# A hybrid decoder layer on one core: products ahead of the next convolution, an attention head ahead of the triangular inverse, sigmoid by table, and VectorE's fourth tap

## The chip, the cores and the metric

The kernel runs on one core of a Trainium2 chip. Its time is the device time of one execution, in microseconds. Before the change it was 982.12 (median of three runs, 981.13 to 982.5). TensorE (PE in the profile), VectorE (DVE), ScalarE (ACT), GpSimd (POOL) and SyncE (SP, which issues the transfers) run their own programs and meet at semaphores.

## The reference, cut to what matters

One layer works on 256 tokens of 1024 channels: a token mixer, a layer norm, a mixture of 64 experts, a layer norm.

```
proj = x @ w_in        # q_a k_a v_a | q_b k_b v_b z_b | a_b b_b | gate_a gate_b
y_a = softmax(q_a k_a^T / sqrt(128), causal) v_a            # 8 heads of 128
qkv = silu(causal_depthwise_conv(concat(q_b, k_b, v_b), conv_w))    # 4 taps
q, k = l2norm(q) / sqrt(128), l2norm(k)
y_b = gated delta rule over chunks, with T = (I + L)^-1, L strictly lower
y_b = rms_norm(y_b) * norm_w * silu(z_b)
merged = sigmoid(gate_a) * (y_a @ w_branch_a) + sigmoid(gate_b) * (y_b @ w_branch_b)
x1 = LN(alpha * x + merged @ w_out);  out = LN(alpha * x1 + moe(x1))
```

## The kernel before, in words

**Tiles of the projections.** Each 1024x128 block of mixer weights is a tile, in the order of `TILES`: for each of the 8 heads vb, kb, qb (tiles 0 to 23), then z (24 to 31), then qa, ka, va, ga for each head (32 to 63), then per head gb, wo of the head before, wb, wa. SP loads a tile into one of 8 buffers (`load_freed`, L401), as soon as the tile 8 before has been split. ScalarE copies it as its high half `whi` (`split`, L958), and VectorE or GpSimd subtracts to get the low half `wlo` (`split_low`, L1299 and L1250; who does it is in `low_by`, L369). TensorE multiplies 3 x 8 times per tile (`project`, L523): high by high, low by high, high by low. There are four split buffers, so ScalarE splits tile n after tile n-4 has been used.

**Convolution.** For each head the three projections land in banks 0 to 2. ScalarE makes one tap (`tap`, L968), a copy with a scale per channel; VectorE adds the other three (`convolve`, L1331), ScalarE applies silu, TensorE transposes the values and, from keys and queries, makes `key_products` (L580), which VectorE multiplies by decays (`products`, L1345) into N, AT and qd1. VectorE's order for head h: convolve(0,h), split_low, convolve(1,h), products(h-2), convolve(2,h). TensorE's key products of head h-1 need products(h-2), since both use bank 3. TensorE's order is vb, value transposes, kb, key products of the head before, qb.

**Inverse.** When all N are there, SP sends the 16x16 diagonal blocks through memory into `nblk` (L427 to L435), VectorE inverts them in `tblk` by halves of 2, 4, 8 (L1402 to L1424) while TensorE is at the z tiles, SP sends them back into TI and U (L436 to L448), and TensorE, ScalarE and VectorE double the size three times (L619 to L641). GpSimd masks AT (L1272). The scan over two chunks follows (L649 to L672), then the norm of its output (`mean_squares`, L673, and ScalarE's Square, Ln, Exp).

**Attention.** For each head TensorE projects qa, ka, va, makes scores, projects ga and transposes v; the probabilities' transposes and product with v come one head later (L697 to L728). ScalarE's and VectorE's programs have the same loop (L1116, L1482). The gate sigmoid(ga) is Exp(-x) on ScalarE, then an addition and a reciprocal on VectorE (L1500, L1501). In head 0 and head 1 VectorE also does the products of the norm, and ScalarE the high half `szhi` (L1147).

**Merge.** For each head h TensorE projects gb, multiplies wo with the merged block of the head before, and projects wb and wa (L746 to L768); ScalarE and VectorE make the gate, the merged block and its halves `mhi` and `mlo` (L1152, L1522). The experts' weights follow, 3 MB for each of 64 experts.

Of the kernel before, what the change touches and what calls it, by code (L numbers as in the profile page):

```python
# [7 lines left out]
F32 = mybir.dt.float32  # L8
# [7 lines left out]
P = 128  # L16
# [105 lines left out]
def build(nc, ctx, x, w_in, dn_conv_w, dn_a_log, dn_dt_bias, dn_norm_w, w_branch_a, w_branch_b, w_out, ln1_g, ln1_b,  # L122
# [41 lines left out]
    nblk = at("nblk", [P, 16, 16], place["v_act"])  # L164
    tblk = at("tblk", [P, 16, 16], place["nblk"])
    ublk = at("ublk", [P, 16, 16], place["tblk"])
    mid = at("mid", [P, 8, 8], place["ublk"])
    spare = at("spare", [P, 512], place["mid"])
# [12 lines left out]
    assert place["spare"] <= SMALL  # L181
# [39 lines left out]
    TI = at("TI", [P, TT, H, P], place["U"])  # L221
    R = at("R", [P, H, DH], place["AT"])
# [36 lines left out]
    tap_done, conv_step, conv_done, act_done = sem("tap_done"), sem("conv_step"), sem("conv_done"), sem("act_done")  # L259
# [8 lines left out]
    scan_mm, scan_act, scan_vec = sem("scan_mm"), sem("scan_act"), sem("scan_vec")  # L268
    rms_act, rms_sum, rms_vec, rms_mm = sem("rms_act"), sem("rms_sum"), sem("rms_vec"), sem("rms_mm")
# [113 lines left out]
    GROWS = 3  # L383
# [6 lines left out]
    def _(sp):  # L390
# [34 lines left out]
        for n in range(8, NTILES):  # L425
# [10 lines left out]
            if n == Z_TILES + 12:  # L436
# [69 lines left out]
    def _(pe):  # L506
# [50 lines left out]
        pe.wait_ge(const_set, 7)  # L557
# [57 lines left out]

        def group(t, g, q):
            return t[:, g // 2, 4 * (g % 2) + q]

        for j in range(GROWS):  # L619
# [36 lines left out]
        pe.wait_ge(at_set, 1)  # L656
# [16 lines left out]
        def mean_squares(n):  # L673

            pe.wait_ge(rms_sum, n + 1)
            mm(bank[4 + n][:], ones[:], osq[:, 2 * n:2 * n + 2].rearrange("p a t -> p (a t)"),
               start=True, stop=True).then_inc(rms_mm, 1)


        def prob_turn(h):  # L680

            pe.wait_ge(att_vec, h * 9 + 7)
            for n in range(3):
                last = tr(bank[5][:, n * P:(n + 1) * P], prob[:, n], ident)
            last.then_inc(p_turned, 1)

        def prob_value(h):

            pe.wait_ge(probT_set, h + 1)
            pe.wait_ge(v_set, h + 1)  # L690
            if h > 0:
                pe.wait_ge(yalo_set, h)
            mm(bank[6][:, 0:P], v_nat[:, 0], probT[:, 0], start=True, stop=True)
            mm(bank[6][:, P:T], v_nat[:, 0], probT[:, 1], start=True, stop=False)
            mm(bank[6][:, P:T], v_nat[:, 1], probT[:, 2], start=False, stop=True).then_inc(pv_done, 1)

        for h in range(H):  # L697
            if h > 0:
                pe.wait_ge(qk_set, h * 2)
            project("qa", h, bank[0])  # L700
            if h == 0:
                for n in range(4):
                    mean_squares(n)
            else:
                prob_turn(h - 1)
            project("ka", h, bank[1])
            if h == 0:
                pe.wait_ge(scan_vec, 12)
            else:
                pe.wait_ge(vT_set, h)  # L710
            project("va", h, bank[2])
            if h == 0:
                pe.wait_ge(rms_act, 8)
            else:
                prob_value(h - 1)
            pe.wait_ge(qk_set, h * 2 + 2)
            if h > 0:
                pe.wait_ge(att_vec, h * 9 - 8)
            mm(bank[4][:, 0:P], qkT[:, 0, 0:P], qkT[:, 1, 0:P], start=True, stop=True)
            mm(bank[4][:, P:3 * P], qkT[:, 0, P:T], qkT[:, 1, :], start=True, stop=True).then_inc(score_done, 1)  # L720
            if h > 0:
                pe.wait_ge(ga_set, h)

            project("ga", h, bank[3])
            pe.wait_ge(vT_set, h + 1)
            for t in range(TT):
                last = tr(bank[7][:, t * P:(t + 1) * P], vT[:, t * P:(t + 1) * P], ident)
            last.then_inc(vT_turned, 1)  # L728
# [17 lines left out]
        for h in range(H):  # L746
# [3 lines left out]
            if h == 0:  # L750
                prob_turn(H - 1)
                pe.wait_ge(szlo_set, 4)
            else:
                if h < H - 1:
                    split_in(number["wo", h - 1])
                    pe.wait_ge(mlo_set, h)
                    project_out(h - 1, 0)
                    project_out(h - 1, 1).then_inc(proj_done, 1)
                pe.wait_ge(mer_vec, h * 5)
# [186 lines left out]
    def _(act):  # L946
# [21 lines left out]
        def tap(k, h):  # L968

            act.wait_ge(proj_done, 3 * h + k + 1)  # L970
            channel = (16, 8, 0)[k] + 72 + h
            A(acc[:, k], bank[k][:, 0:T], ACT.Copy, scale=conv_w[:, channel:channel + 1]).then_inc(tap_done, 1)  # L972

# [24 lines left out]
        act.wait_ge(conv_w_set, 1)  # L998
# [10 lines left out]
        tap(0, 0)  # L1009
        split(4)  # L1010
        tap(1, 0)
# [17 lines left out]
        tap(2, 0)  # L1029
        split(6)  # L1030
        silu(2, 0)
        for h in range(1, H):
            tap(0, h)
# [3 lines left out]
            tap(1, h)  # L1037
# [3 lines left out]
            tap(2, h)  # L1041
# [23 lines left out]
        A(rk[:], rk[:], ACT.Exp, scale=-0.5).then_inc(rk_set, 1)  # L1065

# [38 lines left out]
        def prob_out(h):  # L1105
            if h > 0:
                act.wait_ge(pv_done, h)
            act.wait_ge(p_turned, h + 1)
            A(probT[:].rearrange("p a c -> p (a c)"), bank[5][:, 0:3 * P], ACT.Copy).then_inc(probT_set, 1)

        def value_out(h):
            act.wait_ge(pv_done, h + 1)
            A(row(yahi, h), bank[6][:, 0:T], ACT.Copy).then_inc(yahi_set, 1)

        nc.scalar.preload_act_table_set("exp_and_others")
        for h in range(H):  # L1116
            first = ATT_TILES + 4 * h
            for n in range(2):
                split(first + n + 4)
                act.wait_ge(proj_done, first + n + 1)  # L1120
                if n == 0 and h > 0:
                    act.wait_ge(score_done, h)
                A(qkT[:, n], bank[n][:, 0:T], ACT.Copy).then_inc(qk_set, 1)
            if h > 0:
                prob_out(h - 1)
            split(first + 6)
            act.wait_ge(proj_done, first + 3)
            if h > 0:
                act.wait_ge(vT_turned, h)
            A(vT[:], bank[2][:, 0:T], ACT.Copy).then_inc(vT_set, 1)  # L1130
            if h > 0:
                value_out(h - 1)
            act.wait_ge(att_vec, h * 9 + 4)
            A(prob[:, 0], score[:, 0], ACT.Exp, bias=smx[:, 2:3], accum_out=smx[:, 4:5]).then_inc(exp_set, 1)
            A(prob[:, 1:3].rearrange("p a c -> p (a c)"), score[:, 1:3].rearrange("p a c -> p (a c)"), ACT.Exp,
              bias=smx[:, 3:4], accum_out=smx[:, 5:6]).then_inc(exp_set, 1)
            split(first + 7)
            act.wait_ge(proj_done, first + 4)
            if h > 0:
                act.wait_ge(att_vec, h * 9)  # L1140
# [11 lines left out]
        for h in range(H):  # L1152
# [7 lines left out]
            for m in range(n, number["wa", h] + 1):  # L1160
                split(m + 4)
# [557 lines left out]
```

## Time and profile before

| | us |
|---|---|
| median of three runs | 982.12 |
| the profiled execution | 982.57 |
| its span, first to last instruction | 980.8 |
| PE busy | 893.4 (91%) |
| DVE busy | 398.1 (41%) |
| ACT busy | 324.3 (33%) |
| POOL busy | 135.1 (14%) |

The span is what the trace holds; the 1.8 us around it belong to the execution's time. Busy time is a mean over stretches with different limits, so it is to be read by stretch. `PEclk` in a table is the share of full speed that TensorE's clock was granted, where 1.00 is 2.4 GHz and 0.50 is 1.2 GHz. In a timeline the brackets give the idle time of the engine before the instruction, and what ended it.

### The profile page before, as it was taken

To read this page: it belongs to the slowest core of one execution; us is meant where nothing else is said; L and a number is where in the kernel's file an instruction comes from. 1 tells how busy PE (TensorE), PEld (TensorE's weight loads), DVE (VectorE), ACT (ScalarE), POOL (GpSimd) and SP (SyncE) were. 2 spreads that over 40 slices of the span, in tenths; PEclk is the share of its full clock that TensorE was granted. 3 is DMA by queue.
4 is the path that set the end of the run, shared out by engine and by line. 5 is a ranking of instruction groups with operands and counts; after the bars stand their busy time and mean duration, and the time that the engine had idled before them with its cause. 6 is when DMAs were issued, how large, how long until landed. Compare 5 with 4: busy or idle time off the path is not lost.

```text
span 980.8 us, 14147 instructions
## 1 busy us (share of the span) xinstructions
PE 893.4 (91%) x5436; PEld 619.3 (63%) x5436; DVE 398.1 (41%) x728; ACT 324.3 (33%) x616; POOL 135.1 (14%) x63
## 2 busy tenths in 40 slices
PE   6857668699999988899899999999999999999994
PEld 6857568698999988887655454544544544545542
DVE  4554546944966674446322122222222212222215
ACT  4833434345555443335212121222222212212212
POOL 2422311400343333330000000000000000000000
PEclk9978889899999999999999999999999999999997
DMA  9842423504555795546589999999999999999961
GB/s 256 209 118 65 108 65 72 112 1 130 150 151 153 233 308 155 157 146 252 223 315 376 413 382 386 386 422 422 422 422 422 422 422 421 422 422 422 422 252 44
DMA packets 134287, 261.86 MB, mean 267 GB/s; under 512 B 14080, under 2 KB 106976, under 8 KB 109664
## 3 DMA queue, kind: packets, MB, share of 16 engines
q1 hardware_dynamic: 134240, 261.21, 72.3%
q8 instruction: 33, 0.54, 0.2%
q14 instruction: 14, 0.11, 0.0%
HBM read 259.74 MB, written 1.44 MB: 266 GB/s over the span
## 4 chain that ended last, share of the span: by engine, by line
PE 78%; DVE 13%; ACT 4%; issue 3%; SPq 1%; DMA 1%; ACTq 0%; DVEq 0%
PE bank L860 22%; PE bank L519 20%; PE bank L899 12%; PE bank L831 7%; PE bank L839 6%; DVE acc L1338 2%; DVE wlo L1303 1%; PE bank L588 1%; DVE rk L1348 1%; ACT whi L965 1%; PE bank L633 1%; PE bank L628 1%; PE bank L871 1%; PE bank L876 1%; PE bank L783 1%
## 5 line engine op out<-in xcount | busy, mean ns | idle before, releaser
L860 PE MATMUL bank<-ring,xg 128*64 128x512 f32 x1024 | 225.3, 592 | 0.0
L519 PE MATMUL bank<-xhi,whi 128*128 128x256 f32 x576 | 172.1, 299 | 6.7 <-DVE wlo L1303 6.7
L519 PE MATMUL bank<-xlo,whi 128*128 128x256 f32 x576 | 166.4, 289 | 0.0
L519 PE MATMUL bank<-xhi,wlo 128*128 128x256 f32 x576 | 166.0, 288 | 0.0
L860 PEld LDWEIGHTS bank<-ring,xg 128*64 128x64 f32 x1024 | 74.4, 137 | 144.8 <-issue 144.7
L1254 POOL TENSOR_TENSOR wlo<-mixw,whi 128x1024 fp32r<-128x1024 f32 x50 | 121.1, 2422 | 279.5 <-ACT whi L965 279.5
L965 ACT ACTIVATE whi<-mixw 128x1024 fp32r<-128x1024 f32 x96 | 101.3, 1056 | 88.8 <-PE bank L519 86.6
L519 PEld LDWEIGHTS bank<-xhi,whi 128*128 128x128 f32 x576 | 114.8, 199 | 7.6 <-issue 7.3
L899 PE MATMUL bank<-ring,hidT 128*64 128x512 f32 x512 | 116.9, 598 | 1.3 <-issue 1.3
L519 PEld LDWEIGHTS bank<-xlo,whi 128*128 128x128 f32 x576 | 114.3, 199 | 0.5 <-issue 0.2
L519 PEld LDWEIGHTS bank<-xhi,wlo 128*128 128x128 f32 x576 | 114.0, 198 | 0.0
L1667 DVE SCALAR_TENSOR_TENSOR yr<-bank,wslot,yr 128x512 fp32r<-128x512 f32 x64 | 45.1, 746 | 168.9 <-ACT yr L1234 168.9
L1234 ACT ACTIVATE yr<-bank,wslot 128x512 fp32r<-128x512 f32 x64 | 40.5, 684 | 143.5 <-PE bank L899 143.5
L831 PEld LDWEIGHTS bank<-pick,x1r 128*128 128x128 f32 x544 | 68.9, 190 | 28.1 <-issue 27.8
L1648 DVE TENSOR_TENSOR hid<-gact,bank 128x256 f32<-128x256 f32 x32 | 19.9, 623 | 163.8 <-ACT gact L1226 163.8
L1303 DVE TENSOR_TENSOR wlo<-mixw,whi 128x1024 fp32r<-128x1024 f32 x46 | 66.4, 1450 | 45.9 <-ACT whi L965 45.9
L831 PE MATMUL bank<-pick,x1r 128*128 128x256 f32 x544 | 81.8, 294 | 1.9 <-DVE pick L1632 1.8
L839 PE MATMUL bank<-yr,drop 128*128 128x512 f32 x264 | 76.2, 412 | 2.3 <-DVE yr L1667 2.3
L899 PEld LDWEIGHTS bank<-ring,hidT 128*64 128x64 f32 x512 | 34.3, 136 | 69.0 <-issue 69.0
L1226 ACT ACTIVATE gact<-bank 128x256 f32<-128x256 f32 x32 | 12.3, 385 | 178.2 <-PE bank L860 178.2
L1338 DVE SCALAR_TENSOR_TENSOR acc<-bank,conv_w,acc 128x255 f32<-128x255 f32 (+2 forms) x72 | 34.7, 481 | 62.6 <-ACT acc L972 60.9
L1213 ACT ACTIVATE xg<-bank 128x512 f32<-128x512 f32 x68 | 40.7, 598 | 46.1 <-PE bank L831 46.1
(278 smaller groups left out, 995.4 us busy)
## 6 DMA issues: line engine op xcount, KB each, us to landing
ring<-in_w_gate_e SPq DMA_DIRECT2D x64, 1024.0 KB, 9.9
ring<-in_w_up_e SPq DMA_DIRECT2D x64, 1024.0 KB, 11.9
ring<-in_w_down_e SPq DMA_DIRECT2D x64, 1024.0 KB, 11.5
mixw<-in_w_in SPq DMA_DIRECT2D x72, 512.0 KB, 4.1
mixw<-in_w_branch_b SPq DMA_DIRECT2D x8, 512.0 KB, 4.0
mixw<-in_w_branch_a SPq DMA_DIRECT2D x8, 512.0 KB, 5.0
mixw<-in_w_out SPq DMA_DIRECT2D x8, 512.0 KB, 3.8
x_nat<-in_x SPq DMA_DIRECT2D x2, 512.0 KB, 4.5
```

The costliest lines, as they stand in the source:

```text
L519: last = mm(dst, left[l], right[r], start=start and n == 0, stop=stop and n == 2, skip_group_check=True)
L831: last = mm(into[:, c2 * 256:(c2 + 1) * 256], x1r[:, n // 2, n % 2, k], pick[:, n // 2], start=(n == 0), stop=(n == 3))
L839: last = mm(bank[4 + 2 * t + s][:], drop[:, b, t * P:(t + 1) * P], yr[:, half, s * 512:(s + 1) * 512], start=False, stop=False, skip_group ...
L860: last = mm(bank[0][64 * a:64 * a + 64, :], tokens[:, k, 64 * a:64 * a + 64], ring[:, slot + 3 * a:slot + 3 * a + 2, k * FE:(k + 1) * FE], ...
L899: last = mm(bank[1 + s][64 * a:64 * a + 64, :], hidT[:, f, 64 * a:64 * a + 64], ring[:, slot + 3 * a + 2, f * D + s * 512:f * D + (s + 1) ...
L965: A(whi[:, n % 4].rearrange("p k c -> p (k c)"), mix(n).rearrange("p k c -> p (k c)"), ACT.Copy).then_inc(whi_set, 1)
L1213: A(xg[buffer][:, :, 2 * step:2 * step + 2].rearrange("p a k s -> p k a s"), source[:].rearrange("p (k a s) -> p k a s", k=2, a=2), ACT.Co ...
L1234: A(yr[:, 0, s * 512:(s + 1) * 512], bank[1 + s][:], ACT.Copy, scale=wslot[:, b:b + 1]).then_inc(yhi_set, 1)
L1254: nc.gpsimd.tensor_tensor(wlo[:, n % 4], mix(n), whi[:, n % 4].bitcast(F32), ALU.subtract).then_inc(wlo_set[POOLE], 1)
L1303: v.tensor_tensor(wlo[:, n % 4], mix(n), whi[:, n % 4].bitcast(F32), ALU.subtract).then_inc(wlo_set[VEC], 1)
L1338: step = v.scalar_tensor_tensor(acc[:, k, d:T], bank[k][:, 0:T - d], tap(3 - d), acc[:, k, d:T], ALU.mult, ALU.add)
L1667: v.scalar_tensor_tensor(yr[:, 1, part], bank[1 + s][:], wslot[:, b:b + 1], yr[:, 0, part].bitcast(F32), ALU.mult, ALU.subtract).then_inc( ...
```

## The change

- VectorE makes all four taps: the first by `tensor_scalar` out of the bank; ScalarE's `tap` goes. VectorE's wait for ScalarE's tap becomes one for the projection and one for the silu of the head before, which read the same part of `acc`.
- `products(h - 2)` stands ahead of `convolve(0, h)`.
- Head 0 of attention runs, on all three engines, ahead of the three doublings of the inverse. `nblk`, `tblk`, `ublk`, `mid` and `spare` move to other places of memory for it. SP's transfers of the inverted blocks are issued behind load 39 instead of load 36. The norm's pieces move one head on.
- The low halves of tiles 30, 31, 32 and 34 are placed inside VectorE's block inverses instead of behind them; VectorE instead of GpSimd masks AT.
- sigmoid(ga) is a copy in each head and four Sigmoid activations ahead of the merge; sigmoid(gb) is one Sigmoid activation. VectorE's additions and reciprocals go. A load of the sigmoid table comes in, that of `exp_and_others` goes.
- In the merge ScalarE and VectorE split the tile behind wa after the merged block and not before.

```diff
@@ VectorE, convolution
-            dve.wait_ge(tap_done, 3 * h + k + 1)
+            dve.wait_ge(proj_done, 3 * h + k + 1)
+            if h > 0:
+                dve.wait_ge(act_done, 3 * h - 2 + k)
+            c_steps.then(v.tensor_scalar(acc[:, k], bank[k][:, 0:T], tap(3), None, ALU.mult))
...
         for h in range(1, H):
+            if h > 1:
+                products(h - 2)
             convolve(0, h)
             split_low(3 * h + 4)
             convolve(1, h)
-            if h > 1:
-                products(h - 2)
             convolve(2, h)
@@ VectorE, blocks
         split_low(Z_TILES + 5)
+        split_low(Z_TILES + 6)
...
+        split_low(Z_TILES + 7)
...
+            if b > 2:
+                split_low(Z_TILES + 6 + b // 2)
...
-        split_low(Z_TILES + 6)
-        split_low(Z_TILES + 7)
-        split_low(Z_TILES + 8)
-        split_low(Z_TILES + 10)
+        for g in range(4):
+            v.tensor_tensor(heads(AT, g), heads(AT, g), upper, ALU.mult).then_inc(at_set, 1)
...
+        attend(0)
@@ TensorE
+        pe.wait_ge(conv_done, 3 * H)
+        attend(0)
...
+        pe.wait_ge(att_vec, 1)
+        pe.wait_ge(ga_set, 1)
+        pe.wait_ge(v_set, 1)
         for j in range(GROWS):
...
-        for h in range(H):
+        for h in range(1, H):
+            attend(h)
@@ SP
-            if n == Z_TILES + 12:
+            if n == ATT_TILES + 7:
@@ ScalarE
-        nc.scalar.preload_act_table_set("exp_and_others")
...
-            A(gtmp[:, 0], bank[3][:, 0:T], ACT.Exp, scale=-1.0).then_inc(ga_set, 1)
+            A(row(sga, h), bank[3][:, 0:T], ACT.Copy).then_inc(ga_set, 1)
...
+        nc.scalar.preload_act_table_set("sigmoid_and_others")
+        act.wait_ge(ga_set, H)
+        for n in range(4):
+            A(pair(sga, n), pair(sga, n), ACT.Sigmoid).then_inc(sga_set, 1)
         for h in range(H):
             n = number["gb", h]
-            for m in range(n, number["wa", h] + 1):
+            for m in range(n, number["wb", h] + 1):
                 split(m + 4)
+                if m == n:
+                    act.wait_ge(proj_done, n + 1)
+                    if h > 0:
+                        act.wait_ge(mer_vec, MERGE_VEC * h)
+                    A(gtmp[:, 0], bank[0][:, 0:T], ACT.Sigmoid).then_inc(gb_set, 1)
+            act.wait_ge(mer_vec, MERGE_VEC * (h + 1))
             A(mhi[:, h % 2], merged[:], ACT.Copy).then_inc(mhi_set, 1)
+            split(number["wa", h] + 4)
```

## Rows read from the trace of the kernel before

**Rows 1.** Table of stretches: length, busy PE PEld DVE ACT POOL, clock, DMA share, GB/s

```profile
48.00:142.00 94.00, 59.88 (x401) 56.72 (x402) 49.36 (x102) 36.46 (x84) 26.07 (x11) 0.83 0.35 95
...
500.00:900.00 400.00, 399.33 (x2028) 193.44 (x2028) 94.01 (x186) 85.14 (x159) 0.00 (x0) 1.00 0.99 408
```

**Rows 2.** Timeline of TensorE, first heads: start, us, operation

```profile
34.42 0.36 PE L519 MATMUL bank<-xhi,whi 128*128 128x256 f32 x1
...
44.35 0.36 PE L519 MATMUL bank<-xhi,whi 128*128 128x256 f32 x1
```

**Rows 3.** Waits from 60 to 140 us: in total, times, longest

```profile
PE bank L588 <- DVE qd L1358: 22.7, 4, 5.7
```

**Rows 4.** Chain that ended last, one head: start, us, what

```profile
101.60 0.48 ACT acc L972
...
107.25 2.05 PE bank L588 x4
```

**Rows 5.** Timeline of VectorE, one head, and 253 us

```profile
100.46 1.22 DVE L1303 TENSOR_TENSOR wlo<-mixw,whi 128x1024 fp32r<-128x1024 f32 x1
...
102.11 1.52 DVE L1338 SCALAR_TENSOR_TENSOR acc<-bank,conv_w,acc 128x255 f32<-128x255 f32 x3 [0.43 <-ACT acc L972]
...
103.54 1.92 DVE L1348 TENSOR_SCALAR rk<-ssq 128x2 f32<-128x2 f32 x1
...
253.29 3.41 DVE L1303 TENSOR_TENSOR wlo<-mixw,whi 128x1024 fp32r<-128x1024 f32 x1
```

**Rows 6.** Timeline of GpSimd, same stretches

```profile
103.10 2.34 POOL L1254 TENSOR_TENSOR wlo<-mixw,whi 128x1024 fp32r<-128x1024 f32 x1 [3.56 <-ACT whi L965]
...
253.00 2.61 POOL L1254 TENSOR_TENSOR wlo<-mixw,whi 128x1024 fp32r<-128x1024 f32 x1 [3.91 <-ACT whi L965]
```

**Rows 7.** Timeline of VectorE, from the last product to the inverted blocks

```profile
158.92 0.28 DVE L1358 TENSOR_TENSOR qd<-qk,qd 128x128 f32<-128x128 f32 x1
...
166.92 0.18 DVE L1406 COPY tblk<-nblk 128x8 f32<-128x8 f32 x1 [1.76 <-DMA nblk<-n]
...
176.17 0.38 DVE L1424 COPY ublk<-tblk 128x256 f32<-128x256 f32 x1
```

**Rows 8.** Timeline of TensorE, z tile 6, the inverse's start, head transposes

```profile
177.83 0.55 PE L519 MATMUL bank<-xhi,whi 128*128 128x256 f32 x1 [6.10 <-DVE wlo L1303]
...
187.15 3.03 PE L628 MATMUL bank<-U,LM 128*128 128x128 f32 x25 [0.72 <-DMA U<-u]
...
245.30 0.38 PE L727 MATMUL bank<-const,vT 128*128 128x128 f32 x2
...
258.68 0.38 PE L727 MATMUL bank<-const,vT 128*128 128x128 f32 x2
```

**Rows 9.** Chain that ended last, scan to merge

```profile
228.45 2.87 PE bank L519 x24
...
231.32 3.45 PE bank L676 x8
...
276.84 0.22 PE bank L727 x2
...
360.12 8.74 PE bank L519 x60
...
373.10 8.76 PE bank L519 x60
```

**Rows 10.** Timeline of VectorE, head 1's gate

```profile
260.62 2.33 DVE L1500 TENSOR_SCALAR gtmp<-gtmp 128x256 f32<-128x256 f32 x1 [0.46 <-ACT gtmp L1141]
```

**Rows 11.** Timeline of ScalarE: key squares, table load and split, high half

```profile
92.30 0.28 ACT L992 ACTIVATE spare<-bank 128x128 f32<-128x128 f32 x1 [5.68 <-PE bank L594]
...
237.72 1.28 ACT L1115 ACT_TABLE_LOAD   x1
...
239.01 1.06 ACT L965 ACTIVATE whi<-mixw 128x1024 fp32r<-128x1024 f32 x1
...
265.33 2.62 ACT L1147 ACTIVATE szhi<-szT 128x512 fp32r<-128x512 f32 x4 [4.48 <-DVE szT L1510]
```

More of the change, by code:

```diff
@@ L221, in build @@
     TI = at("TI", [P, TT, H, P], place["U"])
+    nblk = at("nblk", [P, 16, 16], place["szT"])
+    tblk = at("tblk", [P, 16, 16], place["nblk"])
+    ublk = at("ublk", [P, 16, 16], place["tblk"])
+    mid = at("mid", [P, 8, 8], place["ublk"])
+    assert place["mid"] <= place["szT"] + 4096
+    spare = at("spare", [P, 512], place["LM"])
     R = at("R", [P, H, DH], place["AT"])
@@ L613, in _, with mean_squares, prob_turn, prob_value @@
                 key_products(H - 1)
+        def mean_squares(n):
+            pe.wait_ge(rms_sum, n + 1)
+            mm(bank[4 + n][:], ones[:], osq[:, 2 * n:2 * n + 2].rearrange("p a t -> p (a t)"),
+               start=True, stop=True).then_inc(rms_mm, 1)
+        def prob_turn(h):
+            pe.wait_ge(att_vec, ATT_VEC * (h + 1))
+            for n in range(3):
+                last = tr(bank[5][:, n * P:(n + 1) * P], prob[:, n], ident)
+            last.then_inc(p_turned, 1)
+        def prob_value(h):
+            pe.wait_ge(probT_set, h + 1)
+            pe.wait_ge(v_set, h + 1)
+            if h > 0:
+                pe.wait_ge(yalo_set, h)
+            mm(bank[6][:, 0:P], v_nat[:, 0], probT[:, 0], start=True, stop=True)
+            mm(bank[6][:, P:T], v_nat[:, 0], probT[:, 1], start=True, stop=False)
+            mm(bank[6][:, P:T], v_nat[:, 1], probT[:, 2], start=False, stop=True).then_inc(pv_done, 1)
@@ new lines, in attend @@
+        def attend(h):
+            if h > 0:
+                pe.wait_ge(qk_set, h * 2)
+            project("qa", h, bank[0])
+            if h == 1:
+                for n in range(4):
+                    mean_squares(n)
+                pe.wait_ge(rms_act, 8)
+            if h > 0:
+                prob_turn(h - 1)
+            project("ka", h, bank[1])
+            if h > 0:
+                pe.wait_ge(vT_set, h)
+            project("va", h, bank[2])
+            if h > 0:
+                prob_value(h - 1)
+            pe.wait_ge(qk_set, h * 2 + 2)
+            if h > 0:
+                pe.wait_ge(att_vec, ATT_VEC * (h - 1) + 1)
+            else:
+                pe.wait_ge(kd_set, H)
+            mm(bank[4][:, 0:P], qkT[:, 0, 0:P], qkT[:, 1, 0:P], start=True, stop=True)
+            mm(bank[4][:, P:3 * P], qkT[:, 0, P:T], qkT[:, 1, :], start=True, stop=True).then_inc(score_done, 1)
+            if h > 0:
+                pe.wait_ge(ga_set, h)
+            else:
+                pe.wait_ge(pair_set, 5 * H)
+            project("ga", h, bank[3])
+            pe.wait_ge(vT_set, h + 1)
+            if h == 0:
+                pe.wait_ge(z_set, H)
+            for t in range(TT):
+                last = tr(bank[7][:, t * P:(t + 1) * P], vT[:, t * P:(t + 1) * P], ident)
+            last.then_inc(vT_turned, 1)
@@ L1028, in _ @@
         silu(1, 0)
-        tap(2, 0)
         split(6)
@@ L1116, in _ @@
[L1116 to L1140, printed above, removed]
-            A(gtmp[:, 0], bank[3][:, 0:T], ACT.Exp, scale=-1.0).then_inc(ga_set, 1)
-            act.wait_ge(vT_turned, h + 1)
-            A(v_nat[:].rearrange("p t c -> p (t c)"), bank[7][:, 0:T], ACT.Copy).then_inc(v_set, 1)
-            if h == 1:
-                for n in range(4):
-                    act.wait_ge(rms_vec, n + 5)
-                    A(pair(szhi, n), pair(szT, n), ACT.Copy).then_inc(szhi_set, 1)
```

222 lines of the change are left out of this document (92 added, 130 removed).

## The prediction, made before the changed kernel was run

> **What bounds the kernel now.** I read the page's chain by line, then the table by stretches, then one period of each stretch in the chain and the engines' timelines. The expert stretch (the second of [rows 1]) has TensorE busy throughout at full clock and the transfers at 0.99: it starts when the mixer is done and can only shift. The mixer, up to 452 us, isn't so full. From 48 to 142 us TensorE is busy 59.9 of 94 us, at a mean clock of 0.83 [rows 1]: in this stretch a head of value, key and query projections takes some 17.5 us, where the same work without a stall took 44.35 - 34.42 = 9.9 us [rows 2]. The wait is 5.7 us per head, for VectorE's products [rows 3]. The chain shows the loop: the copy that makes the first tap (0.48), three more taps, the small products, then the key products, at 2.05 us, twice what they take at full clock [rows 4]. VectorE and TensorE take turns because products(h-2) stands behind convolve(1,h), which needs this head's kb. One product instruction of 128x2 takes 1.92 us: it ends at 105.46, with GpSimd's `wlo` (105.44); a low half of VectorE's that met one took 3.41 instead of 1.22 and ended 1.1 behind it [rows 5, 6]. So both a 128x2 operation and one with two SBUF inputs wait for a running `wlo`. From 142 to 187 us the 16x16 inverses on VectorE hold back the low halves of the last z tiles (6.1 us wait, then half clock) [rows 7, 8]. After the scan TensorE's first three heads are stretched [rows 8, 9]; each merge head has a chain that ends behind ScalarE's and VectorE's split [rows 9].
>
> **The sum, part by part.** I follow the time of landmarks in the profiled execution (span 980.8, whole 982.57, 0.45 above the median of the three timed runs).
>
> *Order and taps in the convolution.* VectorE's convolution becomes one tap more. No row has a one-input VectorE operation of 256 columns out of PSUM with a per-partition factor; ScalarE's tap was 0.48 [rows 4], a 255-column step is 0.51 from start to start (1.52 for three) [rows 5]. Bounds for the tap: 0.3 and 0.52; I take 0.47, so 2.0 per convolution. Below 0 is excluded, as it is added work. Steady state, zero at the end of convolve(1,h-1): convolve(2,h-1) to 2.05. Meanwhile ScalarE does silu (0.32), the key squares (the first 0.28 of 0.9) and a split (1.06) [rows 11], and GpSimd's `wlo` runs from 2.4 to 4.75 (2.34 [rows 6]). products(h-2) starts at 2.05, 0.3 before GpSimd, so its first instruction costs 0.2 instead of 1.92; the next six end at 3.6 (all but the first were 1.8 from 105.46 to the key products at 107.25, start included); the last, with two SBUF inputs, waits for GpSimd: 4.95. convolve(0,h) to 6.95, split_low (1.22) to 8.15, convolve(1,h) to 10.2. TensorE's own 9.9 fits beside it, so the period is 10.2 and VectorE's, with TensorE idle 0.3 per head and at full clock. The first tap in the set-up lies on the chain to ScalarE's distances: +0.45. Then kb 2 starts at 44.8, qb 2 ends at 52.0 (2.9 + 1.2 + 2.9 later, with starts between), its convolution at 54.0, that of qb 7 five periods on at 105.0. products(6) to 108.0, key products 1.2, squares 1.0, products(7) 1.8: 112.1, against 159.2 [rows 7]. **-47.1.** ScalarE's 24 taps (24 x 0.48) were on the path only here and are in this. If products(h-2) comes 0.3 us later each time, it stands behind GpSimd from 2.05 to 4.75 and the period is 11.8: at most 6 x 1.6 = +9.6.
>
> *Inverses, with head 0 as cover.* The round trip to `nblk` (166.92 - 159.2 = 7.7) and the block chain (176.55 - 166.92 = 9.6) [rows 7] stay. z1 to z7 end at 109.5 + 7 x 2.9 [rows 9] = 129.7 at full clock. VectorE, from 112.1: splits 29, 30, the level masks (2.5) and split 31 wait for z tiles and end at 121.4; the chain with two splits in it (9.6 + 2.4 + memset 0.4) would end at 133.8. But now GpSimd's low halves 33, 35 and 37 (each some 1.1 us behind a projection) fall into the chain, 2.4 us each, where it was idle before; each can hold a two-input instruction for some 2. I take +5: 139. Bounds: 0 (133.8) and +7. From `ublk` to the inverse's first product it was 187.15 - 176.55 = 10.6 [rows 7, 8], nearly all SP issuing and landing, unchanged: 149.7. TensorE covers with head 0: four tiles and scores, 129.7 to 142.3, then idles 7.4. After an idle of 5.7 the key products ran at half speed [rows 3, 4], so I add 2.6 of clock. Without it the inverse is 0.9 shorter (its first round waited for a table load and the v scaling, now done earlier). Queue by queue: VectorE's four A masks (2.5), moved from GpSimd, and head 0's steps end near 149.5, before the first product; ScalarE's head 0 ends near 148; SP's loads 34 to 39 go ahead of the t16 transfers and land by 127, load 40 is issued after them, as before. New waits: TensorE, ahead of the inverse and all behind it, waits for `att_vec` 1 (143), `ga_set` 1 and `v_set` 1 (148), 1.7 before the blocks; from there each us of ScalarE's costs one. ScalarE's head 0 waits for all products (112) behind z7 (130): nothing. VectorE's tap waits for the silu of the head before, some 5 us old: nothing. At the inverse -37.4, at its end **-35.7** (a giving back of 11.4 from the -47.1).
>
> *Scan to head 2.* The scan is unchanged. It ended at 228.45; head 1's transposes came at 258.68, 30.2 later, with heads 0 and 1 between [rows 8, 9]. Now only head 1: qa1 2.9, mean squares 3.5 [rows 9], a wait of 0.9 for ScalarE's logarithms (as before: bank 5 is read), prob turn 0.3, ka and va 5.8, prob value 0.65, scores 0.65, ga 2.9: 17.7. **-12.5.** The 1.28 us table load stood in ScalarE's queue [rows 11]; the next user is now hidden behind ka1. By the Trainium skill, *ScalarE: Activation LUTs*, What ACT_TABLE_LOAD costs, a switch is about 2.66 us, load and drain. Here the split starts 1.29 after the load began; the measured price decides, and by the page the load removed and the one added in the merge would each be 1.4 dearer, the second showing as about +1.
>
> *Head 2.* Heads are 13.38 apart (258.68 - 245.30), this one was 18.16 (276.84 - 258.68) [rows 8, 9]: ScalarE stood at `szhi` for VectorE's `szT`, which stood behind add and reciprocal of the gate, 4.1 us, the add 2.33 of it [rows 10, 11]. Both are gone and the step starts 13.4 into the head; `szhi` ends at 16.8, probT at 20, wanted at 22.4. **-4.8.** Later heads stay at 13.4: VectorE's saving there is worth nothing.
>
> *Merge.* ScalarE now loads the sigmoid table and does four 512-column sigmoids (1.28 + 4 x 0.65, by `szhi` [rows 11]: 3.9) before split 68. First mlo: value_out at 7.2, sigmoids to 11.0, splits, gate and merge to 15.4; it was 16.1: -0.7. Then each period was 13.0 = 8.75 of TensorE and 4.25 of chain with one gb tile (2.9) under it [rows 9]. With the two splits (1.06 and 1.22) behind the merge the chain is 4.25 - 2.28 = 2.0 and lies under gb's 2.9; period 8.75 + 2.9 = 11.65. Six times 1.37: **-8.2.** The moved split of `wa` starts 2 later and has 8 us of room.
>
> Sum: 35.7 + 12.5 + 4.8 + 0.7 + 8.2 = 61.9. 982.6 - 61.9 = 920.7; I say 920.5.
>
> **Rivals.**
>
> A, the locks bite more: products behind GpSimd in every head (+9.6) and, in the block chain, +2: 932. For it: the 128x2 instruction waited 1.7 in each full head of before. Against: order changed by 0.3 us in its favour.
>
> B, the cover fits: the chain meets little of GpSimd (-5), TensorE idles 2.4, no clock is lost (-2.6): 913. For it: VectorE's instructions of the chain are short; against: two have two SBUF inputs in every group of four, and 2.3 us of GpSimd holds one whatever its length.
>
> C, the taps collide, slower than before: VectorE's new tap waits for GpSimd's `wlo` as the 128x2 instruction did. 24 taps x 2.34 = 56 gives 977; with the products, which the same wait holds (+9.6), 986. It decides from a wait of 2.6 us per tap on. For it: that instruction too had a single input. Against: the three steps that began at 102.11, their first source in PSUM, ran their 1.52 although GpSimd began at 103.10 [rows 5, 6]. In the Trainium skill, *SBUF — State Buffer*, Who interferes with whom, scalar ops can enter the two-port mode and block on GpSimd, which speaks for C; *VectorE: DVE Perf Modes*, Why PSUM operands drop a tier, takes PSUM sources out of it. No row shows this form, so C keeps a chance.
>
> D, the cover does nothing: head 0's wait for its gates holds the inverse by as much as it hides (+12.5): 933. Against: ScalarE and VectorE end head 0 near 149, as the blocks land.
>
> **Chances.** Forecast (916 to 927) 0.50, A 0.20, B 0.20, D 0.07, C 0.03 of which 0.02 slower. Range 905 to 935: from B with a convolution at TensorE's own rate (-2) and a shorter set-up, to A and D with some over. This kernel's runs tell 0.2% (2 us) from nothing: faster 0.97, same 0.01, slower 0.02.
>
> **What would show it.** PEclk 1.0 from 48 to 105 us; key products 10.2 apart and each 1.03, not 2.05; the first product instruction 0.2 and not 1.9 (A: 2 or more); the tap 0.47; the last product at 112; the inverse at 150 with TensorE idle 7 ahead of it; 17.7 from the scan's end to head 1's transposes; merge period 11.65. Wrong if a tap lasts over 1 us, if the tiles' loads come late in the shorter head (three tiles in 10.2), or if the expert stretch takes another time than before (the 528.8 us from 452 to the end).

## The result, and the profile after

The changed kernel takes 927.03 us (median of four runs, 924.12 to 928.07), the one before took 982.31 beside it (981.13 to 985.12): a ratio of 0.943, 95% interval 0.940 to 0.946. The forecast was 920.5, its range 905 to 935; 927.03 lies just outside the narrower band of 916 to 927 that had half of the chances. The profiled execution took 928.07 us with a span of 926.3, which is 54.5 less than before; the landmarks below are from it.

First the page of the changed kernel, its busy shares and TensorE's granted clock by slices of the span:

```profile
PE 880.8 (95%) x5436; PEld 611.6 (66%) x5436; DVE 369.5 (40%) x724; ACT 314.7 (34%) x596; POOL 131.5 (14%) x62
...
PEclk9999997999999999999999999999999999999997
```

TensorE's busy time is 12.6 us shorter with as many instructions; the time at half clock that is gone explains at least part of it. The seventh digit is still a 7: TensorE's idle time ahead of the inverse and the inverse's start lie there. Then the table of stretches of the changed kernel, columns as in [rows 1]:

```profile
48.00:110.00 62.00, 59.11 (x469) 57.26 (x467) 59.45 (x126) 30.91 (x78) 26.88 (x12) 1.00 0.54 145
...
392.00:920.00 528.00, 517.31 (x2625) 259.99 (x2623) 142.25 (x301) 119.83 (x219) 2.27 (x2) 0.99 0.90 372
```

Against [rows 1], TensorE is busy 59 of 62 us in the heads of the convolution, at full clock, where it was 60 of 94 at 0.83. VectorE is now the fuller one, 59.45 of 62: the two took turns before and run beside each other now. By landmarks, in us of the span, with my forecast beside:

| stretch | change forecast | change measured |
|---|---|---|
| start to last product (159.2, now 116.1) | -47.1 | -43.1 |
| last product to the inverse's first product (155.2) | +9.7 | +11.1 |
| from there to the scan's end (198.0) | +1.7 | +1.5 |
| scan's end to head 1's transposes (215.4) | -12.5 | -12.8 |
| head 2 | -4.8 | -4.6 |
| heads 3 to 7 | 0 | +0.5 |
| head 7's transposes to the first `mlo` (312.6) | -0.7 | +0.5 |
| merge, to the first statistics of the norm (392.1) | -8.2 | -8.8 |
| the rest, to the end | 0 | +1.2 |
| sum | -61.9 | -54.5 |

The line of the rest is no finding: that stretch is the same in all kernels here, and its length in their profiled executions is anywhere from 532.1 to 534.3 us (533.0 before, 534.2 now). Head 2 was 18.00 before and not 18.16: the prediction took one end from the chain (276.84) and the other from the timeline, which has head 2's transposes at 276.68.

**One head of the convolution.** VectorE's timeline of the changed kernel, start, length, operation: the first head's first product instruction, then a head whose `nbk` step waited and one whose step didn't:

```profile
45.48 1.67 DVE L1357 TENSOR_SCALAR rk<-ssq 128x2 f32<-128x2 f32 x1
...
66.61 0.16 DVE L1357 TENSOR_SCALAR rk<-ssq 128x2 f32<-128x2 f32 x1
...
67.00 2.41 DVE L1359 SCALAR_TENSOR_TENSOR nbk<-beta,rk 128x2 f32<-128x2 f32 x1
...
75.59 0.47 DVE L1345 TENSOR_SCALAR acc<-bank,conv_w 128x256 f32<-128x256 f32 x1
...
77.93 0.16 DVE L1359 SCALAR_TENSOR_TENSOR nbk<-beta,rk 128x2 f32<-128x2 f32 x1
...
79.05 1.47 DVE L1367 TENSOR_TENSOR qd<-qk,qd 128x128 f32<-128x128 f32 x1
```

and GpSimd's, of the same stretch:

```profile
44.73 2.40 POOL L1264 TENSOR_TENSOR wlo<-mixw,whi 128x1024 fp32r<-128x1024 f32 x1 [1.57 <-ACT whi L978]
...
66.99 2.40 POOL L1264 TENSOR_TENSOR wlo<-mixw,whi 128x1024 fp32r<-128x1024 f32 x1 [0.93 <-ACT whi L978]
74.58 2.42 POOL L1264 TENSOR_TENSOR wlo<-mixw,whi 128x1024 fp32r<-128x1024 f32 x1 [5.19 <-ACT whi L978]
77.92 2.44 POOL L1264 TENSOR_TENSOR wlo<-mixw,whi 128x1024 fp32r<-128x1024 f32 x1 [0.92 <-ACT whi L978]
```

I call it the lock below that an instruction of VectorE's waits until a running instruction of GpSimd's ends. The first product instruction is 0.16, as forecast, in all heads but the first, where a `wlo` that had begun at 44.73 made it 1.67. The tap is 0.47 although GpSimd's `wlo` of 74.58 runs over it. But two instructions behind the first comes `nbk`, whose two inputs both lie in SBUF. At 67.00 it met a `wlo` that had begun at 66.99 and took 2.41 for a multiplication of 128x2. At 77.93 the `wlo` had begun at 77.92, and it took 0.16: the two are in a dead heat, and the trace's hundredths don't tell who won. When `nbk` gets by, `qd` waits instead (1.47 instead of 0.28). From products to products the heads are therefore 10.19, 10.94, 10.92, 9.87, 10.92 and 10.94 apart, where I had forecast 10.2 for all. Which heads meet the lock is not fixed by the program: e5_head0_after_scan and e8_old_gate, described below, run the same convolution, and there `nbk` waited in two heads and not in four, and the last product came at 114.6 and 115.3 and not at 116.1.

**The block chain.** VectorE's timeline of the changed kernel, its long instructions only:

```profile
130.93 3.33 DVE L1309 TENSOR_TENSOR wlo<-mixw,whi 128x1024 fp32r<-128x1024 f32 x1
...
137.55 3.27 DVE L1427 TENSOR_TENSOR spare<-nblk,tblk 128x512 f32<-128x512 f32 x1
...
143.50 1.75 DVE L1437 COPY ublk<-tblk 128x256 f32<-128x256 f32 x1
```

and GpSimd's:

```profile
130.78 2.40 POOL L1264 TENSOR_TENSOR wlo<-mixw,whi 128x1024 fp32r<-128x1024 f32 x1 [12.76 <-ACT whi L978]
136.54 3.36 POOL L1264 TENSOR_TENSOR wlo<-mixw,whi 128x1024 fp32r<-128x1024 f32 x1 [3.36 <-ACT whi L978]
142.30 2.71 POOL L1264 TENSOR_TENSOR wlo<-mixw,whi 128x1024 fp32r<-128x1024 f32 x1 [2.40 <-ACT whi L978]
```

Each of the three `wlo` holds one instruction of the chain: 2.1, 2.2 and 1.4 us more than the same instruction takes alone (1.22 here; 1.08 and 0.39 in the experiment e6_chain_free below), 5.7 together where I took 5. Then TensorE, from its timeline of the changed kernel:

```profile
155.24 5.03 PE L695 MATMUL bank<-U,LM 128*128 128x128 f32 x22 [7.55 <-DMA U<-u]
```

It has run out of head 0 and idles 7.55 us (7.4 forecast). The chain of the changed kernel gives what the idle costs behind it, the first stage of the inverse and the same stage one doubling on:

```profile
155.24 6.76 PE bank L695 x32
...
167.32 3.57 PE bank L695 x32
```

So 3.2 us of half clock (2.6 forecast).

**Ahead of the merge.** ScalarE, VectorE and GpSimd in the timeline of the changed kernel:

```profile
303.72 1.28 ACT L1158 ACT_TABLE_LOAD   x1
305.01 2.19 ACT L1161 ACTIVATE sga<-sga 128x512 f32<-128x512 f32 x4
...
309.44 2.39 POOL L1264 TENSOR_TENSOR wlo<-mixw,whi 128x1024 fp32r<-128x1024 f32 x1 [9.42 <-ACT whi L978]
```

and the chain there:

```profile
310.18 1.96 DVE merged L1548
```

The sigmoids begin 1.29 us behind the start of the load. `merged` (two SBUF inputs) starts under a `wlo` of GpSimd's and takes 1.96, where it takes 0.42 in the last merge head, beside no `wlo`. After it TensorE is never idle until the last merge head; the chain shows it as one piece:

```profile
313.17 75.69 PE bank L520 x558
```

### The profile page after: what moved, and what is told of

It is laid out like the page before. It is cut to its first block, busy times and chain, and to the rows that moved or that the text cites. A ratio compares the mean times of both kernels' runs of the same rounds, so it can differ in the third digit from the quotient of the medians.

```text
span 926.3 us, 14143 instructions
## 1 busy us (share of the span) xinstructions
PE 880.8 (95%) x5436; PEld 611.6 (66%) x5436; DVE 369.5 (40%) x724; ACT 314.7 (34%) x596; POOL 131.5 (14%) x62
## 4 chain that ended last, share of the span: by engine, by line
PE 81%; DVE 12%; issue 2%; ACT 2%; SPq 1%; DMA 1%; DVEq 0%; ACTq 0%
PE bank L873 24%; PE bank L520 20%; PE bank L912 12%; PE bank L844 8%; PE bank L852 7%; DVE acc L1347 3%; PE bank L695 2%; DVE wlo L1309 1%; PE bank L700 1%; DVE nbk L1359 1%; DVE acc L1345 1%; PE bank L884 1%; PE bank L889 1%; PE bank L796 1%; PE bank L836 1%
## 5 line engine op out<-in xcount | busy, mean ns | idle before, releaser
L520 PE MATMUL bank<-xhi,whi 128*128 128x256 f32 x576 | 168.5, 292 | 0.4 <-ACT gtmp L1170 0.4
L520 PE MATMUL bank<-xlo,whi 128*128 128x256 f32 x576 | 164.4, 285 | 0.0
L520 PEld LDWEIGHTS bank<-xhi,whi 128*128 128x128 f32 x576 | 111.7, 194 | 0.8 <-ACT gtmp L1170 0.6
L520 PEld LDWEIGHTS bank<-xlo,whi 128*128 128x128 f32 x576 | 111.8, 194 | 0.2
L520 PEld LDWEIGHTS bank<-xhi,wlo 128*128 128x128 f32 x576 | 111.9, 194 | 0.0
L1309 DVE TENSOR_TENSOR wlo<-mixw,whi 128x1024 fp32r<-128x1024 f32 x46 | 59.5, 1293 | 50.9 <-ACT whi L978 50.9
L852 PEld LDWEIGHTS bank<-yr,drop 128*128 128x128 f32 x264 | 46.1, 193 | 9.5 <-DVE yr L1677 3.2
```

The costliest lines, as they stand in the source:

```text
L520: last = mm(dst, left[l], right[r], start=start and n == 0, stop=stop and n == 2, skip_group_check=True)
L852: last = mm(bank[4 + 2 * t + s][:], drop[:, b, t * P:(t + 1) * P], yr[:, half, s * 512:(s + 1) * 512], start=False, stop=False, skip_group ...
L1309: v.tensor_tensor(wlo[:, n % 4], mix(n), whi[:, n % 4].bitcast(F32), ALU.subtract).then_inc(wlo_set[VEC], 1)
```

## The experiments

Twelve kernels were compared, the changed one and eleven more; ratios are to the kernel before, with 95% intervals, and 1% is 9.8 us. Unless said otherwise an edit is to the changed kernel. The changed kernel's 927.0 is the number to hold the medians against.

### The tap back to ScalarE

```diff
@@ ScalarE
+            act.wait_ge(proj_done, 3 * h + k + 1)
+            A(acc[:, k], bank[k][:, 0:T], ACT.Copy, scale=...).then_inc(tap_done, 1)
@@ VectorE
-            c_steps.then(v.tensor_scalar(acc[:, k], bank[k][:, 0:T], tap(3), None, ALU.mult))
+            dve.wait_ge(tap_done, 3 * h + k + 1)
```

> The change, with the first tap back on ScalarE. My theory (VectorE's queue and the waits behind GpSimd set the head, the place of the tap hardly counts): ScalarE makes tap 2 only behind the silu and the key squares of tap 1's head, so VectorE starts convolve(2) 1.7 us late and saves 3 x 0.5; the head takes 11.2 us instead of 10.9: 929, between 927 and 932. Rival (the fourth tap on VectorE is worth its 0.48 per convolution, 24 of them): 938 or more. Second rival (VectorE is the bound and is relieved of 1.5 per head): 918.

929.9 us (0.9465, 0.9446 to 0.9485), as expected: 2.9 more than the changed kernel, with intervals that just overlap, so the place of the tap is worth little, some 3 us. The way there is worth seeing. VectorE and GpSimd, from this kernel's timelines:

```profile
88.70 1.99 DVE L1367 TENSOR_SCALAR rk<-ssq 128x2 f32<-128x2 f32 x1
...
88.26 2.41 POOL L1277 TENSOR_TENSOR wlo<-mixw,whi 128x1024 fp32r<-128x1024 f32 x1 [0.73 <-ACT whi L978]
```

With less work in each convolution on VectorE the products start 0.44 us behind GpSimd instead of 0.4 ahead of it; the lock takes `rk` in every head, and the period is 10.99.

### The order of the products undone

```diff
-            if h > 1:
-                products(h - 2)
             convolve(0, h)
             split_low(3 * h + 4)
             convolve(1, h)
+            if h > 1:
+                products(h - 2)
             convolve(2, h)
```

> The change, with products(h-2) back behind convolve(1,h). Theory (the order is worth nearly all of the convolution stretch): the head goes back to 17.4 us with key products at half clock, six heads x 6.7 = +40: 967. Rival (the taps or the covered head 0 carry a good part of it): 945 or less.

963.97 us (0.9816, 0.9796 to 0.9837): the order alone carries 37 of the 55 us (40 expected). Its timeline has what [rows 3] and [rows 4] had, the wait and the half-speed key products:

```profile
88.68 2.05 PE L589 MATMUL bank<-qk 128*128 128x256 f32 x4 [5.39 <-DVE qd L1367]
```

### `nbk` without a second SBUF tensor

Two `tensor_scalar` of 128x1, with `beta` as the factor per partition:

```diff
-            p_steps.then(v.scalar_tensor_tensor(nbk[:, :, h], beta[:, :, h], -1.0, rk2[:, :, h], ALU.mult, ALU.mult))
+            for t in range(TT):
+                v.tensor_scalar(nbk[:, t, h:h + 1], rk2[:, t, h:h + 1], beta[:, t, h:h + 1], -1.0, ALU.mult, ALU.mult)
```

> The change, with the small product nbk made by two instructions of 128x1 with a factor per partition, one SBUF tensor input each, in place of one with two. Theory (in the long heads of 10.93 us that instruction loses 2.2 us behind GpSimd's low half, because it has two SBUF inputs): it takes 0.17 in every head, the head takes 10.2, the last product comes 3 us earlier: 924. Rival (any VectorE instruction at that place waits, whatever its inputs): no change, 927, and 128x1 instructions of 2.4 us in the trace.

920.7 us (0.9377, 0.9359 to 0.9395), 6.3 less, where I expected 3. The step, in this kernel's VectorE timeline and GpSimd's, ends in a third of a microsecond although GpSimd began 0.01 before it:

```profile
76.23 0.34 DVE L1360 TENSOR_SCALAR nbk<-rk,beta 128x1 f32<-128x1 f32 x2
...
76.22 2.41 POOL L1264 TENSOR_TENSOR wlo<-mixw,whi 128x1024 fp32r<-128x1024 f32 x1 [0.92 <-ACT whi L978]
```

The heads are 9.83 apart and bound by TensorE, the last product comes at 112.4 (112.1 in the forecast) and the inverse starts at 150.3, 5.0 earlier. This shows that `nbk` held the long heads. That 112.4 is so near the forecast is partly chance: the first head's `rk` still waits (1.67), which the forecast didn't have, and the heads are 0.4 shorter than its 10.2. The 1.3 us beyond the landmark are within the scatter of the expert stretch.

### All of `qd` in one instruction at the end, on top of e3_nbk_one_input

```diff
-            v.tensor_tensor(qd1[:, h], qk[:, 0, h, P:T], qd1[:, h], ALU.mult).then_inc(pair_set, 1)
...
+        v.tensor_tensor(qd1[:], qk[:, 0, :, P:T], qd1[:], ALU.mult).then_inc(qd_set, 1)
```

> As the one before, and the product of the queries with qd1, which has two SBUF inputs too, is made once for all heads behind the level masks instead of in each head. Theory (VectorE is then below TensorE's 9.95 us per head): head 9.95, last product 5 to 6 us earlier than in the change, 1.2 us given back by the one large product: 922. Rival (VectorE's own work without waits is the bound already): head 10.2, 924.

923.27 us (0.9395, 0.9376 to 0.9415): near the number, but not by the reason given. Taking `qd` out of each head moved the next head's products into GpSimd's instruction, every second time, as VectorE's and GpSimd's timelines of this kernel show:

```profile
75.18 0.16 DVE L1360 TENSOR_SCALAR rk<-ssq 128x2 f32<-128x2 f32 x1
84.56 2.09 DVE L1360 TENSOR_SCALAR rk<-ssq 128x2 f32<-128x2 f32 x1
95.14 0.16 DVE L1360 TENSOR_SCALAR rk<-ssq 128x2 f32<-128x2 f32 x1
...
84.22 2.40 POOL L1267 TENSOR_TENSOR wlo<-mixw,whi 128x1024 fp32r<-128x1024 f32 x1 [0.94 <-ACT whi L980]
```

The heads are then 9.4 and 10.6 apart by turns, instead of 9.83. And the large `qd` (1.22) stood ahead of the block chain. The same work in fewer instructions is 2.6 us slower than e3_nbk_one_input by the medians; the intervals overlap, so the sign is likely and not certain.

### Head 0 behind the scan

```diff
@@ TensorE, ScalarE, VectorE
-        attend(0)
         (the inverse and the scan)
+        attend(0)
```

> The change, with attention head 0 back behind the scan on all three engines (ahead of the norm's squares); the rest stays. Theory (head 0 lay in the time of the blocks' transfers, which is otherwise idle): 13.4 us of head 0 come back on the path, and some 4 are won since fewer of GpSimd's low halves meet the block chain: 936. Rival D of the prediction (the cover hides nothing): 927 or less.

939.91 us (0.9572, 0.9543 to 0.9601): the cover is worth 12.9; I had expected 9. TensorE's timeline of this kernel:

```profile
152.48 6.57 PE L694 MATMUL bank<-U,LM 128*128 128x128 f32 x32 [19.41 <-DMA U<-u]
```

TensorE idles 19.4 us instead of 7.6, and the inverse starts 2.8 earlier than with the cover. But 1.6 of that had come by the last product (114.6 instead of 116.1), since `nbk` waited in two heads and not in four, which this edit doesn't touch. Some 1.2 are left, in these two traces, as what the cover costs the chain.

### The block chain free of GpSimd, on top of e3_nbk_one_input

Low halves 33 and 35 go to VectorE, and GpSimd waits for the inverted blocks before 37.

```diff
-        return VEC if n < ATT_TILES else n % 2
+        return VEC if n < ATT_TILES + 4 else n % 2
...
+            if n == ATT_TILES + 4:
+                pool.wait_ge(t16_set, 2)
```

> On top of the kernel with nbk of one input (920.7): VectorE makes the low halves of tiles 33 to 35 too, 33 inside the block chain, 34 and 35 behind it, and GpSimd waits with tile 37 until the blocks are inverted, so that none of GpSimd's low halves meets the chain. Theory (5.8 us of the chain's 18 are waits behind GpSimd, 1 low half is moved behind it, and TensorE's idle time ahead of the inverse falls from 8 to 3 us): chain about 13 us, no half clock in the inverse's first products (-2.5): 913. Rival (the low halves that VectorE takes on hold up the chain or TensorE by as much): 920.

918.11 us (0.9354, 0.9334 to 0.9374), a miss: 2.6 less than e3_nbk_one_input, with intervals that overlap, where I had expected 7.7. The chain did what it should: 12.0 us instead of 17.7, with no instruction that waits (VectorE's timeline of this kernel):

```profile
129.04 1.08 DVE L1434 TENSOR_TENSOR spare<-nblk,tblk 128x512 f32<-128x512 f32 x1
...
132.76 0.39 DVE L1444 COPY ublk<-tblk 128x256 f32<-128x256 f32 x1
```

But of the 6.7 us by which the last copy ended earlier 4.9 were left at the inverse (145.39 instead of 150.28), and 0.9 of them had come by the last product, ahead of the chain. TensorE still idled there and its first stage ran at half clock (0.50 from 145 to 149 us), where I had expected none. The chain of this kernel shows where:

```profile
132.75 2.84 DMA t<-tblk
...
135.68 0.32 SPq L448
...
142.67 0.44 SPq L448
...
143.16 2.10 DMA U<-u
```

Once VectorE is out of the way, the transfer of `tblk` to memory is what counts, which was hidden under the wait of `ublk`; then SP issues the way back, one transfer each 0.49 us from 135.7 to 143.1. That queue, not a compute engine, is the longest piece between the last block and the inverse.

### The merge's splits alone, in the kernel before

```diff
-            for m in range(n, number["wa", h] + 1):
+            for m in range(n, number["wb", h] + 1):
                 split(m + 4)
...
             A(mhi[:, h % 2], merged[:], ACT.Copy).then_inc(mhi_set, 1)
+            split(number["wa", h] + 4)
```

> The kernel before, with one part of the change alone: in the merge, ScalarE and VectorE split the tile behind wa after the merged block. Theory (the two splits, 2.3 us, stood in the chain between wa and mlo, where TensorE had one gb tile of 2.9 us): merge period from 13.0 to 11.4 or 11.65, six or seven times: 973. Rival (the gates' additions and reciprocals on VectorE set the period, and only the sigmoid table frees it): 980 or more.

971.11 us (0.9889, 0.9863 to 0.9916). The period is 11.38 instead of 13.0 and the merge 8.8 us shorter (973 expected). The part works alone as it does in the whole.

### The old sigmoid of gate a

```diff
-            A(row(sga, h), bank[3][:, 0:T], ACT.Copy).then_inc(ga_set, 1)
+            A(gtmp[:, 0], bank[3][:, 0:T], ACT.Exp, scale=-1.0).then_inc(ga_set, 1)
...
+            a_steps.then(v.tensor_scalar(gtmp[:, 0], gtmp[:, 0], 1.0, None, ALU.add))
+            a_steps.did(v.reciprocal(row(sga, h), gtmp[:, 0]))
```

> The change, with sigmoid(ga) made as before: Exp on ScalarE in each head, an addition and a reciprocal on VectorE; no Sigmoid activations ahead of the merge (the gate of gb stays a Sigmoid). Theory (VectorE's 4.1 us put szT and with it ScalarE's high half late, in one head, and are hidden in all others): that head takes some 18 us instead of 13.4, +4.8, and the merge starts 2.6 earlier: 929. Rival (the gate costs in every head): 940 or more.

926.44 us (0.9435, 0.9411 to 0.9458): no difference that can be told, where I had expected +2. In its trace the last product came 0.8 earlier than in the changed kernel's, by the lock's luck. Both effects of the gate are there all the same. The head with the `szT` step takes 16.54 instead of 13.85 (18 expected), since TensorE waits for ScalarE (the waits of this kernel, in total, times, longest):

```profile
PE bank L637 <- ACT probT L1071: 2.9, 1, 2.9
```

and the first `mlo` comes 14.4 behind head 7's transposes instead of 16.5. A gain of 2.7 is paid back as 2.1 ahead of the merge.

### No lock left

On top of e6_chain_free: `qd` in one instruction, placed ahead of the z splits, where VectorE waits for TensorE anyway, and the other 128x2 step as two of 128x1.

```diff
-            p_steps.then(v.tensor_scalar(rk2[:, :, h], ssq[:, :, h], L2_EPS, None, ALU.add))
+            p_steps.did(v.tensor_scalar(rk2[:, 0, h:h + 1], ssq[:, 0, h:h + 1], L2_EPS, None, ALU.add))
+            p_steps.then(v.tensor_scalar(rk2[:, 1, h:h + 1], ssq[:, 1, h:h + 1], L2_EPS, None, ALU.add))
```

> The kernel with the free chain (918.1), and in the convolution stretch nothing on VectorE that was seen waiting for GpSimd: the first product instruction (one input, 128x2) becomes two of 128x1, and the query product of all heads is made once, ahead of split 29, where VectorE idles for z tiles. Theory (what waits is an instruction that reads through both of VectorE's input paths: two SBUF tensors, or one SBUF tensor of an even count): no instruction of the products is longer than 0.4 us, also the first head's (2.1 before), head period 9.83 by TensorE, last product at 109.5 instead of 111.2: 916.5. Rival (any one-input instruction that starts beside a running low half waits, as the 128x2 did): 128x1 instructions of 2 us in every second head, 919.

915.13 us (0.9322, 0.9309 to 0.9335), as expected, and 11.9 less than the changed kernel. VectorE's timeline, and GpSimd's beside it:

```profile
94.35 0.14 DVE L1362 TENSOR_SCALAR rk<-ssq 128x1 f32<-128x1 f32 x1
94.41 0.14 DVE L1363 TENSOR_SCALAR rk<-ssq 128x1 f32<-128x1 f32 x1
94.58 0.17 DVE L1364 RECIPROCAL rk<-rk 128x2 f32<-128x2 f32 x1
94.79 0.34 DVE L1366 TENSOR_SCALAR nbk<-rk,beta 128x1 f32<-128x1 f32 x2
...
93.59 2.41 POOL L1267 TENSOR_TENSOR wlo<-mixw,whi 128x1024 fp32r<-128x1024 f32 x1 [1.03 <-ACT whi L980]
```

The products now begin in the middle of GpSimd's instruction and none of them waits. The reciprocal between the two steps didn't either (94.58, 0.17), although it has 128x2 in and out: an even count alone doesn't make an instruction wait. In the Trainium skill, *SBUF — State Buffer*, Who interferes with whom, an instruction with one SBUF input outside the two-port modes stays clear of GpSimd, and *VectorE: DVE Perf Modes*, What auto-detection actually checks, lets an instruction with a single source into such a mode where the outermost sizes of source and destination are both even or equal. The trace agrees for the 128x2 `tensor_scalar` (1.99 and 2.09 beside a `wlo`). The 128x1 step has equal sizes, and yet it took 0.14: there the measurement decides. TensorE is busy 57.00 of 57 us in the table of stretches:

```profile
48.00:105.00 57.00, 57.00 (x460) 56.07 (x459) 47.72 (x125) 32.47 (x77) 27.95 (x12) 1.00 0.58 157
```

### The idle time filled, with eight products and with four

On top of e9_no_two_port_waits: products whose result nobody reads, ahead of the inverse. In e11 the 8 is a 4.

```diff
+        for _ in range(8):
+            mm(bank[5][:], ident, const[:, CONST["levels"][0]:CONST["levels"][0] + 512], start=True, stop=True)
```

> As the one before, and TensorE makes eight products of 128x512 that nobody reads, after head 0's value transposes, where it otherwise waits some 4.4 us for the inverted blocks. Theory (the inverse's first products ran at half clock because TensorE had stood idle): these eight take 3.5 us, the first stage of the inverse takes 3.6 instead of 6.05: 914. Rival (the clock falls for another reason, or the extra products end later than the blocks come): no gain or up to +1: 916.5 to 917.5.

> As e10, with four unread 128x512 products ahead of the inverse instead of eight (their results are overwritten; the layer's result stays). In e10 the eight ran from 140.5 to 147.6 us and the inverse began behind them, at full clock; in e9 the blocks were there at 144.2. Theory (what is lost there is the half clock alone, and eight products were simply too long): the four end near 144.1, the inverse begins at 144.2 to 144.5 at a granted clock of 1.00, its first stage takes 3.7 us instead of 6.8, and the end is 2.5 to 3 us earlier than e9: 912.4. Rival (the stage's length is given back behind it, as ScalarE and VectorE between the doublings or the scan set the end): inverse end as in e9 and e10, 915.

Eight: 916.04 us (0.9332, 0.9319 to 0.9345), a miss: I had priced the eight at 3.5 us, and they took 6.9. Four: 913.71 (0.9309, 0.9293 to 0.9324), the lowest median of all, between the theory's 912.4 and the rival's 915. The chain with eight:

```profile
140.92 6.87 PE bank L687 x16
147.79 3.57 PE bank L700 x32
```

with four:

```profile
143.81 2.00 DMA U<-u
145.81 0.14 issue
145.95 3.81 PE bank L700 x32
```

and without them, in e9_no_two_port_waits, from TensorE's timeline:

```profile
144.18 6.76 PE L696 MATMUL bank<-U,LM 128*128 128x128 f32 x32 [4.08 <-DMA U<-u]
```

Both give the first stage its full clock (3.7 and 3.8 instead of 6.8). The eight last 7 us and end some 2.7 behind the time at which the blocks would have been there, so that what the clock gives they take. The four end ahead of the blocks. Its profiled execution was 1.4 late already at the last product (111.46 instead of 110.08), so I measure from there to the start of the scan's product of `R` and `U`: 71.2 without, 70.7 with eight, 68.6 with four. The 2.6 are there; between the medians it is 1.4, with intervals that overlap, so of the whole time the gain is likely and not certain.

## Why the prediction held, and where it missed

**The convolution's order** was right in kind: key products 1.1 instead of 2.05, clock 1.00, the first product 0.16, a TensorE without waits to speak of. The size was 4.0 too large, by two steps. One is the set-up: "its convolution at 54.0" follows TensorE's tiles alone, but VectorE's queue was the path, its first product instruction waited 1.5 us behind the `wlo` of 44.73, and that convolution ended at 55.7. That is 1.7. The other is "the next six end at 3.6 (all but the first were 1.8)": among those six is `nbk`, and I had priced the group by a head in which the first instruction had already sat out GpSimd's `wlo`, so that the rest ran free. Once the first got by, the lock was still to be paid by the next instruction that can meet it. I had listed only the last (`qd`) as such. The five periods took 53.6 us instead of 51.0, which is 2.6. e3_nbk_one_input and e9_no_two_port_waits show it. How large this was is partly chance, as the number of heads that wait differs from trace to trace. Rival A had the right place and mechanism, the lock, with 1.6 us per head; what came was 0.75 in four of six heads.

**The tap** cost 0.47 beside a running GpSimd, the value taken; rival C is refuted.

**To the inverse.** Chain waits 5.7 instead of 5, idle 7.55 instead of 7.4, half clock 3.2 instead of 2.6: held. What I missed by 1.8 is the stretch before: VectorE's splits 29 to 31 and the masks ended 11.1 behind the last product and not 9.3, as they wait for z tiles and ScalarE's halves. The way through SP gave 0.7 back. Rival B fell: all three of GpSimd's instructions met the chain. Rival D fell too: in e5_head0_after_scan the kernel without the cover is 12.9 us slower.

**Scan to head 1** was 17.4 for 17.7, **head 2** 13.38 for 13.4; it gained 4.6 and not 4.8, as it had been 18.00. The step "later heads stay at 13.4" missed by 0.5 in head 3 (13.85), where the norm's pieces now stand; e8_old_gate, with 16.54 in that place, shows how near ScalarE's work there is to the bound.

**Ahead of the merge** the step "sigmoids to 11.0" held (11.1, as ScalarE began 0.4 later and the four sigmoids took 2.2 instead of 2.6), and the one behind it, "splits, gate and merge to 15.4", did not: `merged` sat 1.5 under GpSimd. The forecast gain of 0.7 became a loss of 0.5. That the sum of all sigmoid edits is nothing was in neither: I had booked 4.8 for head 2 and 0.7 here, against the kernel before. In the order after the change the old gate costs only 2.7 in the heads and gains 2.1 ahead of the merge.

**The merge** had a period of 11.38 for 11.65. TensorE isn't idle there, so 11.38 is its own time for a head, and the sum of 8.75 and 2.9 was 0.3 too large. That -8.8 is so near -8.2 hides two differences: up to the last head but one the merge gained 10.3, and the last head, from one `mlo` to the next, took 8.5 instead of 7.0 and gave 1.5 back. e7_merge_split_alone has the same 11.38 and 8.5.

So of the 7.4 us by which the sum was too large, 2.6 are `nbk`, 1.7 the set-up, 1.4 lie between the last product and the inverse, 1.2 ahead of the merge, 1.2 in the experts' scatter and 0.7 in heads 2 to 7; the end of the convolution, the scan's stretch, head 1 and the merge gave back 1.4.

What stays open: why the transfer of `tblk` takes 2.84 us in e6_chain_free, whether faster on its own or together with that of `ublk`. I had no run that parts them. Open too is why the last merge head takes 1.5 us longer than before.

## What to carry to other kernels

When two engines share a lock, list every instruction that can meet it, not the one that the trace shows waiting: removing the first waiter hands the wait to the next, and less work in a head can make it longer (10.6 us instead of 9.83 in every second head of e4_qd_late). Here steps of one column, with the second operand as a factor per partition, cost some 0.1 us more than the step of two and saved its wait of 2. Cover for an idle time has a right length: none left the first stage at half clock here, four products kept it at full, and eight ended behind the data.

## What the runs showed of the hardware

- A 128x2 `TENSOR_SCALAR` or `SCALAR_TENSOR_TENSOR` of VectorE's takes 0.16 us alone and up to 2.4 when GpSimd's 128x1024 subtraction holds it; who wins at 0.01 us apart changes from head to head (67.00 and 77.93 above).
- 128x1 `tensor_scalar` steps never waited, in all 32 of e9_no_two_port_waits, 28 of them in heads where a `wlo` of GpSimd's was running; nor did the 128x2 `RECIPROCAL` beside them (0.17).
- TensorE came back at half clock (0.50 from 144 to 148 us) after 4.08 us of idle in e9_no_two_port_waits, and at full clock after 1.03 us in e11_four_products_in_the_idle. With the four products the granted clock was 1.00 throughout that place.
- Behind a table load of 1.28 us ScalarE's next function began at once, 1.29 behind the load's start.
